# Halo frames inside the ordinary tiles, and an engine order computed from estimated durations

**Trace summary.** One profiled execution on the slowest core, in us unless ns is written; L12 is line 12 of the kernel. 1 busy time (PEld: TensorE's weight loads), 2 busy tenths in 40 slices (PEclk: granted clock), 3 DMA queues, 4 the chain that ended last, 5 costly groups with the idle time before them and its releaser, 6 DMA issues.

```text
span 1177.4 us, 15172 instructions; the slowest of 8 cores (1167.4 to 1177.4 us)
## 1 busy us (share of the span) xinstructions
PE 1116.3 (95%) x5680; PEld 511.6 (43%) x5680; DVE 409.6 (35%) x708; ACT 274.9 (23%) x514; POOL 48.4 (4%) x95
## 2 busy tenths in 40 slices
PE   0899999999999999999996999999999999999995
PEld 0344445444444444444442444444444444444442
DVE  3312222225886412124252221212488642121124
ACT  4211111112333311122123111111334331111112
POOL 0000000000000000000000000000000000000000
PEclk9999999989999999999998999999999999999998
DMA  8975433246029363222687363216603935323303
GB/s 219 188 118 77 64 50 51 43 70 113 5 45 166 66 118 61 50 50 44 102 135 223 73 123 57 50 26 112 97 20 56 167 64 107 61 50 53 54 18 143
DMA packets 23495, 99.79 MB, mean 85 GB/s; under 512 B 3584, under 2 KB 3712, under 8 KB 17024
## 3 DMA queue, kind: packets, MB, share of 16 engines
q0 software_dynamic: 13104, 81.93, 41.8%
q1 hardware_dynamic: 10320, 16.90, 4.5%
HBM read 172.35 MB, written 8.39 MB: 154 GB/s over the span
## 4 chain that ended last, share of the span: by engine, by line
PE 88%; DMA 6%; DVE 2%; ACT 1%; issue 1%; SPq 1%; DVEq 0%; ACTq 0%; POOLq 0%
PE ps L309 86%; DMA outT<-xs 3%; DMA xs<-xT 2%; DMA ring<-wst 1%; PE ps L314 1%; DVE hb L368 1%; PE ps L341 1%; DVE xs L363 1%; ACT sq L327 1%; SPq L621 0%; DVE sq L333 0%; DVE xs L593 0%; DVE xs L446 0%; ACT rstd L354 0%; ACT rstd L357 0%
## 5 line engine op out<-in xcount | busy, mean ns | idle before, releaser
L309 PE MATMUL ps<-hb,ring 128*128 128x512 bf16 x3232 | 707.8, 381 | 0.5 <-DVE zext L510 0.5
L309 PEld LDWEIGHTS ps<-hb,ring 128*128 128x128 bf16 x3232 | 316.1, 98 | 381.8 <-issue 6.7
L309 PE MATMUL ps<-hid,ring 128*128 128x512 bf16 x1664 | 365.9, 381 | 0.0
L410 DVE TENSOR_TENSOR hid<-silu,ps 128x512 bf16<-128x512 f32 x176 | 120.2, 687 | 440.5 <-PE ps L309 434.8
L309 PEld LDWEIGHTS ps<-hid,ring 128*128 128x128 bf16 x1664 | 163.2, 98 | 197.9 <-issue 3.5
L407 ACT ACTIVATE silu<-ps 128x512 f32<-128x512 f32 (+1 forms) x198 | 108.3, 551 | 468.0 <-PE ps L309 449.9
L327 ACT ACTIVATE sq<-xs 128x512 bf16<-128x512 f32 x128 | 78.2, 627 | 315.1 <-DVE xs L446 246.0
L446 DVE SCALAR_TENSOR_TENSOR xs<-ps,xs 128x512 f32<-128x512 f32 x64 | 43.8, 690 | 156.9 <-PE ps L309 152.2
L271 POOL DMA_DIRECT2D ring<-wst x90 | 47.6, 531 | 1067.2 <-PE ps L309 945.3
L368 DVE SCALAR_TENSOR_TENSOR hb<-xs,gains_sb,rstd 128x512 bf16<-128x512 f32 x96 | 65.1, 747 | 32.6 <-ACT rstd L357 30.3
L333 DVE TENSOR_TENSOR sq<-sq 128x512 bf16<-128x512 bf16 x96 | 40.7, 425 | 83.4 <-ACT sq L327 81.0
(11 more groups left out here) (43 smaller groups left out, 170.7 us busy)
## 6 DMA issues: line engine op xcount, KB each, us to landing
ring<-wst POOLq DMA_DIRECT2D x50, 1024.0 KB, 10.7
ring<-wst POOLq DMA_DIRECT2D x32, 704.0 KB, 7.3
xs<-xT SPq DMA_DIRECT2D x16, 512.0 KB, 12.0
outT<-xs SPq DMA_DIRECT2D x16, 512.0 KB, 5.4
ring<-wst POOLq DMA_DIRECT2D x8, 768.0 KB, 8.5
poolw_sb<-poolw POOLq DMA_DIRECT2D x1, 128.0 KB, 10.5
xH<-xT SPq DMA_DIRECT2D x1, 64.0 KB, 4.3
invc_sb<-invc SPq DMA_DIRECT2D x1, 32.0 KB, 5.7
```

Source lines behind the costliest of these rows:

```text
L309: ins = pe.matmul(banks[bank][:, 0:W], lhsT=l, rhs=r, start=(i == 0), stop=(i == n - 1))
L410: S.add("dve", lambda e, si=si, bu=bu, W=W, t=t, f=f: e.tensor_tensor(out=hid_ap(t, f), in0=silu[:, si, 0:W], in1=banks[bu][:, 0:W], op=AL ...
```

**Starting point.**

| | before |
|---|---|
| median of 3 executions (range) | 1178.34 us (1175.97 to 1178.76) |
| profiled execution's own time, as its span | 1177.4 us |
| spans of the eight cores | 1167.4 to 1177.4 us |
| PE busy / DVE busy / ACT busy | 1116.3 (95%) / 409.6 (35%) / 274.9 (23%) us |
| mean granted TensorE clock, slowest core | 0.987 |
| chain that ended last | 88% PE, 6% DMA, 2% DVE |
| last matmul of the last down projection ends at | 1163.1 us |
| first 128x512 gate matmul starts at | 31.21 us |

**Task.**

```python
def rms_norm(x, g):
    return x * lax.rsqrt(jnp.mean(x * x, axis=-1, keepdims=True) + EPS) * g

def swiglu(h, w_gate, w_up, w_down):          # 1024 -> 2816 -> 1024
    return (jax.nn.silu(h @ w_gate) * (h @ w_up)) @ w_down

x = x + 0.5 * swiglu(rms_norm(x, norm_ffn1), ffn1_w_gate, ffn1_w_up, ffn1_w_down)
proj = rms_norm(x, norm_mix) @ w_in           # v, gate_b, gate_c, u: 512 columns each
y_a = gate_b * causal_depthwise_conv(gate_c * v, conv_w)       # 3 taps
pooled = multiscale_pool_minus_self(u)        # trailing means over 2, 4, 8, 16 frames, minus u
y_b = einsum("bsgc,gcd->bsgd", pooled, pool_w) * pool_scale
x = x + concat(y_a, y_b) @ w_out
x = x + 0.5 * swiglu(rms_norm(x, norm_ffn2), ffn2_w_gate, ffn2_w_up, ffn2_w_down)
return rms_norm(x, norm_final)
```

**Modification.** A core gets 2056 frames instead of 2048 and 16: the second half of a sequence begins 16 frames after the first core's start of it would (the two halves overlap by 16 frames, and the host drops the doubled ones). They lie in five tiles of 512, 512, 512, 264 and 256, in two groups of two and three tiles. Tile H and its buffers are gone; pooled values go to rows of `hid` that are free then. x and the output are laid out in memory so that a transfer is contiguous for each partition. The first weight slab is loaded in four parts, the second in two, after the third quarter of the second tile of x; the first slab's matmuls of tile A run over four banks, chunk by chunk. The squares are added into one accumulator, so each norm has one ones-matmul instead of two. Operations of ACT and DVE, and the ones-matmuls and pooling matmuls of PE ("floating"), are ordered by a list scheduler from estimated durations. The first convolution tap moves from DVE to ACT. Same-engine dependences on ACT and DVE now all carry a wait, not only read-after-write ones.

```diff
+TOK = (SEQ + HALO) // 2
+WIDTHS = (512, 512, 512, 264, 256)
+GROUPS = ((0, 1), (2, 3, 4))
+XW = (520, 512, 512)
+XHOME = ((0, 0), (1, 0), (2, 0), (0, 0), (0, 264))
+XPIECES = (("l", "r"), ("a",), ("a",), ("l",), ("r",))
+HPIECES = (("a",), ("l", "r"), ("a",), ("l",), ("r",))
+WO_ORDER = (0, 1, 2, 4, 5, 6, 3, 7)
 
 NSLOT = 6
 SLOT = 4096
...
+def ns_pe(w):
+    return max(1.7 + w / 2.4, 100.0)
...
+    def order(self):
+        while left:
+            best = None
+            for e in ENGS:
+                pick = None
+                if e in fixed and head[e] < len(fixed[e]):
+                    op = fixed[e][head[e]]
+                    if missing[op] == 0:
+                        pick = (max(free[e], ready[op]), op.prio, op.seq, op)
+                for op in cand.get(e, ()):
+                    key = (max(free[e], ready[op]), op.prio, op.seq, op)
+                    if op.floating:
+                        key = (key[0], -1.0, op.seq, op)
+                    if pick is None or key[:3] < pick[:3]:
+                        pick = key
+                if pick is not None and (best is None or pick[0] < best[0]):
+                    best = pick
+            assert best is not None, [fixed[e][head[e]].name for e in fixed if head[e] < len(fixed[e])]
+            start, op = best[0], best[3]
+            e = op.eng
+            op.start = start
+            if op.dma_key is not None:
+                free[e] = start + ISSUE
+                dma_free = max(dma_free, start + ISSUE) + op.nbytes / DMA_RATE
+                op.done = dma_free + DMA_LAT
+            else:
+                cost = op.cost
+                if op.table is not None and op.table != table:
+                    table = op.table
+                    cost += 1300.0
+                op.done = free[e] = start + cost
+            if e in fixed and not op.floating:
+                head[e] += 1
+            else:
+                cand[e].remove(op)
+            op.pos = len(self.ops[e])
+            self.ops[e].append(op)
+            left -= 1
+            for u in users[op]:
+                missing[u] -= 1
+                if missing[u] == 0:
+                    offer(u)
...
-                        if eng == "pe" or kind != "raw":
+                        if eng == "pe":
...
+        def load_slab(name, parts=1, after=()):
             off, n = SLABS[name]
             slot = nxt("slot", NSLOT)
             assert slot not in slab_slot.values(), (name, slot, slab_slot)
             slab_slot[name] = slot
-            nload[0] += 1
-            S.add("pool",
-                  lambda e, slot=slot, off=off, n=n: e.dma_start(out=ring[:, slot, 0:n], in_=wst[:, off:off + n]),
-                  writes=[("ring", slot)], dma_key=("ring", slot), name=f"ld{name}",
-                  extra_deps=([xload_ops["A0q1"]] if nload[0] <= 1 else [xload_ops["B0"]] if nload[0] <= NSLOT else []))
+            step = n // parts
+            for q in range(parts):
+                S.add("pool",
+                      lambda e, slot=slot, lo=q * step, hi=(q + 1) * step, off=off: e.dma_start(
+                          out=ring[:, slot, lo:hi], in_=wst[:, off + lo:off + hi]),
+                      writes=[("ring", slot, k) for k in range(4 // parts * q, 4 // parts * (q + 1))],
+                      dma_key=("ring", slot, q), name=f"ld{name}", nbytes=128 * 4 * step,
+                      extra_deps=after if q == 0 else ())
             return slot
...
+        def norm_finish(t, gi, final=False, late=0.0, step=0.0):
             W = t.W
-            if t.is_H:
-                bank = next_bank()
-                mm_group(bank, W, [(ones[:, :], sqH[:, c, :]) for c in range(DC)],
-                         reads=[("sqH", c) for c in range(DC)] + [("ones",)], name="ssH")
-            else:
-                bank = 6 + t.par
+            bank = float_bank()
+            k = t.sqf
+            S.add("pe", lambda pe, bank=bank, k=k, W=W: pe.matmul(banks[bank][:, 0:W], lhsT=ones[:, :],
+                                                                rhs=sqf[:, k, 0:W], start=True, stop=True),
+                  reads=[("sqf", k), ("ones",)], writes=[("ps", bank)], name="ss", cost=ns_pe(W), floating=True)
             S.add("act", lambda e, t=t, bank=bank, W=W: e.activation(out=rstd_ap(t), in_=banks[bank][:, 0:W], func=AF.Ln,
                                                                      bias=epsb[:, 0:1], scale=1.0),
-                  reads=[("ps", bank), ("eps",)], writes=[rstd_reg(t)], name="ln")
+                  reads=[("ps", bank), ("eps",)], writes=rstd_reg(t), name="ln", cost=ns_act(W), table="ln")
             S.add("act", lambda e, t=t: e.activation(out=rstd_ap(t), in_=rstd_ap(t), func=AF.Exp, scale=-0.5),
-                  reads=[rstd_reg(t)], writes=[rstd_reg(t)], name="exp")
-
-        def norm_apply(t, gi, final, chunks):
-            for c in chunks:
-                if final:
-                    S.add("dve", lambda e, t=t, c=c, gi=gi: e.scalar_tensor_tensor(
-                        out=x_ap(t, c), in0=x_ap(t, c), scalar=gains[:, gi, c:c + 1], in1=rstd_ap(t),
-                        op0=ALU.mult, op1=ALU.mult),
-                        reads=[x_reg(t, c), rstd_reg(t), ("c_gains",)], writes=[x_reg(t, c)], name="fin")
+                  reads=rstd_reg(t), writes=rstd_reg(t), name="exp", cost=ns_act(W), table="ln")
...
+        def gu_work(s, slot, t, nf):
+            fi = 0
+            while fi < 2:
+                take = max(nf, 1)
+                bl = [[next_bank(), next_bank()] for k in range(take)]
+                if nf:
+                    for kc in range(DC):
+                        for k in range(take):
+                            for gu in range(2):
+                                mm_one(bl[k][gu], t.W, gu_l(slot, kc, gu, fi + k), h_ap(t, kc), kc == 0, kc == DC - 1,
...
+        def gateup(k, tiles, skew, wide=(), hooks={}):
+            work = [(s, tiles[0]) for s in range(skew)]
+            for t in tiles[1:]:
+                work += [(s, t) for s in range(skew)]
             for s in range(skew, 11):
-                slot = load_slab(("gu", k, s))
-                for t in tiles:
...
+        A, B, C, Dt, E = tiles
+        load_const(gains[:, :, :], gains_d[:, :, :], ("c_gains",), 0)
+        load_x(A)
+        xb = load_x(B)
+        load_slab(("gu", 1, 0), parts=4, after=[xb[2]])
+        load_slab(("gu", 1, 1), parts=2)
+        load_slab(("gu", 1, 2))
+        load_const(convw[:, :, :], convw_d[:, :, :], ("c_convw",), 1)
+        load_const(pscale[:, :], pscale_d[:, :], ("c_pscale",), 2)
+        load_const(invc[:, :, :], invc_d[:, :, :], ("c_invc",), 3)
+        initial_norm(A)
+        initial_norm(B)
+        gateup(1, [A, B], 1, wide=[0])
+        load_const(poolw[:, :, :], poolw_d[:, :, :], ("poolw",), 4, eng="pool")
+        down(1, [A, B], lambda t: norm_finish(t, G_MIX))
+        mark = S.all[-1]
+        w_in([A, B])
+        w_out([A, B], lambda t: norm_finish(t, G_FFN2))
+        gateup(2, [A, B], 3)
+        load_x(C, after=[[op for op in S.all if op.name == "gu"][-40]])
+        def end1(t):
+            norm_finish(t, G_FINAL, final=True, step=800.0)
+            if t is A:
+                load_x(Dt)
+                load_x(E)
+        initial_norm(C)
+        down(2, [A, B], end1)
+        gateup(1, [C, Dt, E], 5, hooks={1: lambda: initial_norm(Dt, step=300.0), 2: lambda: initial_norm(E, step=300.0)})
+        down(1, [C, Dt, E], lambda t: norm_finish(t, G_MIX))
+        w_in([C, Dt, E])
+        w_out([C, Dt, E], lambda t: norm_finish(t, G_FFN2))
+        gateup(2, [C, Dt, E], 3)
+        down(2, [C, Dt, E], lambda t: norm_finish(t, G_FINAL, final=True, step=(0.0 if t is E else 500.0)))
+        S.add("sp", lambda e: None, reads=[("out", t.name, q) for t in tiles for q in range(4)], name="final")
+        S.order()
```

More of the change, by code:

```diff
@@ L3 @@
 import concourse.mybir as mybir
+from contextlib import ExitStack
 from concourse.bass_utils import run_bass_kernel_spmd
@@ L87, with ns_dve, ns_stt, ns_act @@
 ENGS = ("pe", "act", "dve", "pool", "sp")
+def ns_pe(w):
+    return max(1.7 + w / 2.4, 100.0)
+def ns_dve(w):
+    return 160.0 + w / 0.96
+def ns_stt(w):
+    return 215.0 + w / 0.96
+def ns_act(w):
+    return 200.0 + w / 1.2
+ISSUE = 600.0
+DMA_LAT = 2000.0
+DMA_RATE = 290.0
+HOP = 120.0
+PE_TAIL = 200.0
 class Op:
-    __slots__ = ("eng", "emit", "deps", "pos", "signal", "sigidx", "dma_key", "dma_cnt", "name", "waits")
+    __slots__ = ("eng", "emit", "deps", "pos", "signal", "sigidx", "dma_key", "dma_cnt", "name", "waits",
+                 "cost", "nbytes", "seq", "prio", "floating", "start", "done", "table")
     def __init__(self, eng, emit, name):
@@ L101, in __init__ @@
         self.waits = []
+        self.done = None
+        self.floating = False
+        self.table = None
 class Sched:
     def __init__(self):
+        self.all = []
         self.ops = {e: [] for e in ENGS}
@@ L108, in __init__, with add @@
```

(200 more changed lines are left out.)

440 lines of the change are left out of this document (137 added, 303 removed).

**Estimate beforehand.** PE work and idle time were taken to bound the kernel: 1178.3 - 20 + 4.3 + 3 - 8 - 7 - 3.5 = 1147 us, against 1136 us summed from the other side before any gap; 1142 us was taken, range 1130 to 1157.

**Effect.** New time over old: 0.9672, so faster.

The new kernel takes 1138.41 us (median of 4, 1138.26 to 1138.81) against 1177.64 us: ratio 0.9672, 95% interval 0.9657 to 0.9686, 39 us less. The profiled execution has a span of 1136.8 us (before: 1177.4 us).

The account below looks back on a forecast made before the run.

Parts of the forecast that it names:

- TensorE bounds the kernel: Whole kernel: outside the start, a few gaps and the tail PE is busy without a break, so PE work and idle time count.
- the halo tile costs 20 us of matmuls: Tile H removed: 648 matmuls at 0.031 us each make 20 us less.
- 8 more columns cost 4.3 us: Every tile set grows by 8 columns, 0.4% of about 1090 us, which adds 4.3 us.
- 1248 more matmuls 3 us: Three-tile group: 1248 more matmuls, each with a fixed part near 2 to 3 ns, add 3 us.
- The feared way to the slower side (1192 us): Half-width matmuls not hiding weight loads: 20 ns more each, 2496 of them add 50 us, about 1192 us; slower given 0.05.
- the start gives 8 us: Start: first slab no longer shares queues with x, and no 3.77 us wait for the second slab; gain 8 us.
- The forecast's other reason: Start: PE doesn't wait 3.77 us for the second slab, nor fall back to 0.43 us a matmul; part of the 8 us.
- the gaps inside give 7 us net: Idle stretches of 4.2 and 9.3 us, mostly early ones-matmuls: computed order removes most; 7 us net after unslacked floating matmuls and DVE crowding.
- the narrow tail saves 3.5 us: After the last matmul: eight vector operations and a store on 256 columns rather than 512 save about 3.5 of 14.3 us.
- two sums: 1147 us from the old time less each change; 1136 us from start 27, matmuls 1092, slow clock 3, overhead 3, tail 11.

**Why the prediction was right, and where its sizes were off.**

The forecast was 1142 us in a range of 1130 to 1157, and 1138.4 us was measured, a gain of 39 us.

The main cause has two halves of about the same size. First, halo frames as columns instead of a tile: leaving the 16-frame tile out of the kernel before saved 22.9 us (ratio 0.9806, 1155.6 us), while the new kernel without its halo, and in four tiles of 512 instead of five, took 1133.6 us against 1138.1 us beside it, 4.5 us less. That is 18.4 us. A weight load and a matmul for 16 columns cost 0.031 us, and there were 640 of them; 8 more columns in all other matmuls cost about 4.2 us by an estimate (1256 x 8 columns at 2.4 GHz). The 4.5 us are that and what cutting the last tile in two costs and saves, which nearly cancel. (The second half of a sequence starts at frame 2040 and the first ends at 2056; these 16 frames are the halo.) Second, with no halo and four tiles of 512 in both, the new order, start and norms give about 20 us (ratio 0.9806 to 0.9638 of the kernel before, 1155.6 to 1133.6 us). The profiled executions of those two kernels are 21.9 us apart: 8.2 us less idle TensorE at the start, 7.0 us less in the middle, and 6.9 us less busy time, of which sixteen ones-matmuls of 0.216 us are 3.4 us and the rest is mostly time at a lower clock. Their tails are alike (13.3 and 13.5 us idle). The two halves, 18.4 and 19.8 us, add up to the 38.2 us (ratio 0.9676) that the new kernel gained in the run beside them; they must, being steps of one path, and another path could split them a little differently.

Step by step:

- That TensorE bounds the kernel, and that its work and idle time add up to the answer: right. The span fell by 40.6 us, idle time by 21.7 and busy time by 18.9.
- That the halo tile costs 20 us of matmuls: right for the matmuls (the forecast counted 648, the profile has 640, and 19.4 us of busy time went with them), and too small for the tile. TensorE also waited 1.45 and 0.73 us around its down projection and norm near 241 us, and the clock was granted at 0.68 and 0.57 of full speed for nine microseconds, which cost 3.0 us; without the tile the same windows are fully busy at clock 1.00.
- That 8 more columns cost 4.3 us and 1248 more matmuls 3 us: right. Windows of unbroken work give 2.1 to 2.2 ns of fixed time for a matmul, at 512 columns and at 258, and the new kernel was 7.8 us busier than the same kernel without both. The feared way to the slower side (1192 us), narrow matmuls that don't hide their weight loads, did not occur. The forecast left out that one ones-matmul for a norm instead of two saves 3.4 us.
- That the start gives 8 us: right in size, 7.1 us less idle. It rests partly on the slab in quarters: loaded whole, with matmuls two banks at a time, the first gate matmul started at 29.85 us instead of 24.66, and the kernel took 1142.7 us, 3 to 4 us more. The forecast's other reason holds in the trace too: the wait of 3.77 us for the second slab is gone. The first sixteen matmuls are still slow, at 0.37 us each.
- That the gaps inside give 7 us net: mis-sized. Idle time between 60 and 1120 us fell from 15.7 to 3.0 us, 12.7, and some 3 us at half clock after the 8.85 us wait went with it. The forecast charged floating matmuls without slack and 256-column projections with several us of new waits; the trace has 2.9 us. And it gave the gain to the computed order alone. Part of the idle time belonged to the halo tile: leaving that out of the kernel before brought idle time in the middle from 15.7 to 11.0 us. Of the largest wait, 8.85 us before a ones-matmul of the last 512-column tile, a later place in the order of the kernel before left 4.7 us (1175.3 us in all, 3 us gained), and the new kernel in four tiles of 512, its order computed as well, still had 3.96 us of it. Cutting that tile in two removed it: its data landed 1.4 us earlier and the ones-matmul of its norm ran 3.2 us earlier.
- That the narrow tail saves 3.5 us: too large, it was 1.9. Work of the narrow tile on the vector engine stood behind the final scaling of the tile before it. The chain of the new kernel's end (start us, length us, what):

```profile
1124.89 1.70 DVE xs L474 x4
1126.59 0.20 DVE acc L457
1126.80 0.34 DVE xs L552
```

  Line 474 is the other tile's final scaling. The last matmul's result, ready near 1124.5 us, was first touched by line 552 at 1126.8 us.

The forecast had two sums: 1147 us by taking each change off the time before, and 1136 us by adding up the new kernel's matmuls, start and tail with no gap between. The 1142 is a value chosen between them, so that it lies 3.6 us from the result is in part luck. The first sum was 8.6 us too high, mostly through the gaps, the clock and the ones-matmuls; the second, without charges for new waits, came closer. What stays open is how the 20 us divide between the computed order, the new layout of x and the output in memory, the first convolution tap on ACT, and the other parts: no run took any of these away by itself.

**What to carry to other kernels.**

A tile that is much narrower than the others costs as many weight loads and instructions as a full one; if its columns can ride in the full tiles, even by computing some frames twice, the cost falls to about that of its columns, here from 22.9 us to an estimated 4.2. Cut a tile where its data come late, and not elsewhere: one cut removed a wait of 4 us, and a second cut, of a tile that nothing waited for, added 18 to 20 us. The PSUM banks in rotation then hold half as much time (5.2 us instead of 10.3), and an engine that empties them and is away for 9 us stops the matmuls. Before a wait is blamed on its place in the order, look at when the data land and how much work stands before it: the place recovered 4.1 of 8.85 us, the rest needed a narrower tile.

**What was not expected of the hardware.**

- A weight load of 128 columns and a matmul of 16 passed every 31 ns (176 of them in 4.9 us busy is 28 ns), although one load is listed with 96 to 98 ns. Matmuls on 256 columns took 2.1 ns over their columns, as those on 512 did: there the loads were hidden completely.
- A stretch with waits of 1.45 and 0.73 us and 88 matmuls of 16 columns before and between them was followed by a granted clock of 1.2 GHz (0.50 from 243 to 249 us), whereas a single wait of 2.01 us, before 287.1 us and with eight such matmuls in front, left it at 1.00. Which part of the stretch mattered isn't shown.
- A switch between the tables of logarithm and silu on ACT takes 1.28 us each time. The computed order doesn't avoid switches: 25 instead of 15, and 23 in four tiles of 512. The Trainium skill, ScalarE: Activation LUTs, section What ACT_TABLE_LOAD costs, gives about 1283 ns for the load, as in every trace here, and 1380 ns more for a drain; in the run with the third tile cut as well, the activation before a load ends at 608.07 us, the load runs from 608.08, and the next activation starts at 609.37, so that no drain of that length is seen on either side.
